# Laying out the samples' branch of a head anew in a two-layer hybrid decoder step

## What was changed

On GpSimd the key products of samples 0 to 3 now follow each other in step 0, those of 4 to 6 in step 2 and that of 7 in step 3; the gathers move with them (pages 4 to 7 in step 1, values from step 3 on). The low part of the next head's value weights is made in step 4 and not in step 1, but for the last head of a layer. VectorE's sums of products follow, and its minimum moves from step 4 to step 3. On TensorE the samples' sum is spread through bank 7 and not 6; the two transposes of the values swap banks; the small transpose of the next query comes behind the first third of the fill; in step 5 the two key transposes of the next head have fill matmuls between them; the second half of the samples' values moves from the end of step 6 into step 7, ahead of the last part of the fill. No instruction is added or removed.

```diff
--- before.py
+++ after.py
@@ -646,7 +646,7 @@
                           ).then_inc(bank_full[b], 1)
 
             def spread_sums(it):
-                b = claim(pe, ("sw", it), 6)
+                b = claim(pe, ("sw", it), 7)
                 pe.wait_ge(soft_sum_done, it + 1)
                 pe.matmul(bank[:, b, 0:16], ones, soft_sum, start=True, stop=True).then_inc(bank_full[b], 1)
 
@@ -765,9 +765,9 @@
                         elif not final:
                             scores(it + 1, 0)
                         turn_p(it, s, 0)
+                        take(fill, part)
                         if s == 7 and not final:
                             small_q(it + 1)
-                        take(fill, part)
                         if len(rounds(ORDER[s])) > 1:
                             turn_p(it, s, 1)
                         take(fill, part)
@@ -778,28 +778,31 @@
                         elif h:
                             turn_out(it - 1, QT_N - 1)
                         if s == 0:
-                            turn_v(it, 0, 7)
-                            turn_v(it, 1, 6)
+                            turn_v(it, 0, 6)
+                            turn_v(it, 1, 7)
                             small_v(it)
                             if h:
                                 turn_out(it - 1, QT_N)
                         if s == 4:
                             turn_minima(it)
+                        rest = counts[s] - 2 * part
                         if s == 5:
                             if not final:
                                 turn_k(it + 1, 0, 6)
+                            take(fill, rest - 4)
+                            rest = 4
+                            if not final:
                                 turn_k(it + 1, 1, 7)
-                        if s == 7 and not final:
-                            small_k(it + 1)
+                            sample_values(it, 0)
+                        if s == 7:
+                            if not final:
+                                small_k(it + 1)
+                            sample_values(it, 1)
                         if final and s == 0:
                             weigh(it, s)
-                        if s == 5:
-                            sample_values(it, 0)
-                        take(fill, counts[s] - 2 * part)
+                        take(fill, rest)
                         if s == 4:
                             spread_minima(it)
-                        if s == 6:
-                            sample_values(it, 1)
                         if s == 7:
                             sample_out(it, next(banks))
                         if not (final and s == 0):
@@ -1262,26 +1265,27 @@
                             rms(it - 1, QT_N - 1)
                             rms(it - 1, QT_N)
                         if s == 0:
-                            k_product(it, 0)
-                            k_product(it, 1)
+                            for n in range(4):
+                                k_product(it, n)
                         if s == 1:
                             load(it, 4)
-                            k_product(it, 2)
                             load(it, 5)
-                            k_product(it, 3)
-                            split_lo(l, U_V(h + 1))
+                            if final:
+                                split_lo(l, U_V(h + 1))
+                            load(it, 6)
+                            load(it, 7)
                         if s == 2:
-                            load(it, 6)
-                            k_product(it, 4)
-                            load(it, 7)
+                            for n in range(4, 7):
+                                k_product(it, n)
                         if s == 3:
-                            k_product(it, 5)
+                            k_product(it, 7)
                             load(it, 8)
-                            k_product(it, 6)
+                            load(it, 9)
                         if s == 4:
-                            k_product(it, 7)
-                            for n in (9, 10, 11):
-                                load(it, n)
+                            if not final:
+                                split_lo(l, U_V(h + 1))
+                            load(it, 10)
+                            load(it, 11)
                         if s == 5:
                             if not final:
                                 split_lo(l, U_K(h + 2))
@@ -1620,8 +1624,10 @@
                             if not final:
                                 take_k_tok(it + 1)
                             take_values(it, 0)
-                        if s == 7 and not final:
-                            take_small_k(it + 1)
+                        if s == 7:
+                            if not final:
+                                take_small_k(it + 1)
+                            take_values(it, 1)
                         if final:
                             for n in slices_in(s, FILL_OUT, NT * SLICE_OUT):
                                 split_hi(l, U_O + SLOTS + n)
@@ -1630,8 +1636,6 @@
                                 (take_k, take_q, take_v)[n // NT](it + 1, n % NT)
                             if s in (3, 5):
                                 split_hi(l, (U_K, U_Q)[s // 5](h + 2))
-                        if s == 6:
-                            take_values(it, 1)
                 it = l * N_HEADS + N_HEADS - 1
                 square(it, QT_N)
                 for n in range(sum(FILL_OUT) // (NT * SLICE_OUT), KC):
@@ -2137,10 +2141,11 @@
                         if final and s == 0:
                             for c in range(CHUNKS + 1):
                                 chunk_low(l, c)
-                        for b in ((0, 1), (2, 3), (4,), (5, 6), (7,), (), (), ())[s]:
+                        for b in ((0, 1), (2, 3), (4, 5), (6, 7), (), (), (), ())[s]:
                             k_sum(it, b)
+                        if s == 3:
+                            soft_minima(it)
                         if s == 4:
-                            soft_minima(it)
                             soft_least(it)
                             if not final:
                                 rope_k(it + 1)
```

## The program it belongs to

```python
def diff_core(q, k, v, q_pos, k_pos, lam):
    s = jnp.einsum('bqhcd,bkhcd->bhcqk', q, k).astype(F32) * (HEAD_DIM ** -0.5)
    mask = k_pos[None, :] <= q_pos[:, None]
    s = jnp.where(mask, s, -jnp.inf)
    p = jax.nn.softmax(s, axis=-1)
    a = p[:, :, 0] - lam * p[:, :, 1]
    return jnp.einsum('bhqk,bkhe->bqhe', a.astype(v.dtype), v)

def sample_attention(q, k, v, lam, *, pos, cache_k_l, cache_v_l, page_table):
    DB, T = q.shape[0], q.shape[1]
    past = page_table.shape[1] * cache_k_l.shape[1]
    k_past = cache_k_l[page_table].reshape(DB, past, N_HEADS, 2, HEAD_DIM)
    v_past = cache_v_l[page_table].reshape(DB, past, N_HEADS, VDIM)
    k_all = jnp.concatenate([k_past, k.astype(k_past.dtype)], axis=1)
    v_all = jnp.concatenate([v_past, v.astype(v_past.dtype)], axis=1)
    k_pos = jnp.arange(past + T, dtype=jnp.int32)
    return diff_core(q, k_all, v_all, pos, k_pos, lam)

def layer(x, pos, prev_pool, prev_conv, attend, lam_init, p):
    h = rms_norm(x, p['norm1_g'])
    proj = h @ p['w_in']
    ...
    q, k = rope(q, pos), rope(k, pos)
    ...
    o = attend(q, k, v, lam)
    attn_y = (rms_norm(o, p['subln_g']) * (1.0 - lam_init)).reshape(B, T, ATTN_W)
    x = x + jnp.concatenate([pool_y, attn_y.astype(pool_y.dtype)], axis=-1) @ p['w_out']
    f, new_conv = conv_ffn(rms_norm(x, p['norm2_g']), ...)
    return x + f, k, v, new_pool, new_conv
```

## Where the time went without the edit

| what | value |
| --- | --- |
| median of 3 runs | 2679.53 us (2674.64 to 2681.28) |
| the profiled execution's own time | 2683.66 us |
| its span in the profile | 2681.7 us |
| TensorE busy | 2510.6 us, 94% |
| TensorE's share of the chain that ended last | 82% |
| VectorE busy | 1415.7 us, 53% |
| ScalarE busy | 728.1 us, 27% |
| GpSimd busy | 792.7 us, 30% |
| granted TensorE clock, mean | 0.967 |

### Profiler output for the unedited kernel

The page is one execution under the profiler, slowest core; times in us unless marked ns, Lnnn a source line. Parts: engine busy times, 40 slices in busy tenths (PEclk is TensorE's granted clock), DMA queues, the critical chain, the costliest instruction groups (busy, mean ns, idle before and its releaser), DMA issues.

```text
span 2681.7 us, 40943 instructions
## 1 busy us (share of the span) xinstructions
PE 2510.6 (94%) x16378; PEld 2358.7 (88%) x16378; DVE 1415.7 (53%) x1917; ACT 728.1 (27%) x1385; POOL 792.7 (30%) x539
## 2 busy tenths in 40 slices
PE   7988879889999999999998889898999999999996
PEld 7877768889999999999897777788999999999996
DVE  6656455364444555554575555545544455555446
ACT  4234442331111111111143343324211111111114
POOL 2166545212212212212123566531221221221210
PEclk9989989999999999999999999899999999999997
DMA  4255553111111111111123555530211011111101
GB/s 155 91 159 172 161 182 107 48 48 48 41 42 36 47 47 47 47 47 67 40 60 127 163 156 160 168 94 10 71 42 44 34 47 47 47 47 47 47 24 64
DMA packets 79041, 210.23 MB, mean 78 GB/s; under 512 B 9354, under 2 KB 30626, under 8 KB 78672
## 3 DMA queue, kind: packets, MB, share of 16 engines
q1 hardware_dynamic: 58304, 140.50, 15.8%
q0 software_dynamic: 18496, 67.58, 8.0%
q10 hardware_dynamic: 2144, 0.79, 0.1%
HBM read 180.83 MB, written 20.01 MB: 75 GB/s over the span
## 4 chain that ended last, share of the span: by engine, by line
PE 82%; DVE 6%; issue 4%; ACT 4%; DMA 2%; POOL 2%; ACTq 0%; SPq 0%; DVEq 0%; POOLq 0%
PE bank L845 35%; PE bank L869 19%; PE bank L508 9%; PE bank L523 5%; PE bank L607 2%; PE bank L582 2%; DMA arena<-in_cache_v,idx 1%; PE bank L663 1%; PE bank L596 1%; PE bank L686 1%; PE bank L908 1%; DVE arena L1837 1%; POOL w_lo L1195 1%; ACT arena L1462 1%; POOL arena L1231 1%
## 5 line engine op out<-in xcount | busy, mean ns | idle before, releaser
L1311 POOL TENSOR_TENSOR w_lo<-w_raw,w_hi 128x1024 fp32r<-128x1024 f32 x126 | 310.5, 2464 | 1176.5 <-ACT w_hi L1659 1176.5
L2211 DVE TENSOR_TENSOR resid<-bank,resid 128x1032 f32<-128x1032 f32 x336 | 414.2, 1233 | 97.2 <-PE bank L869 97.2
L845 PE MATMUL bank<-act_hi,w_hi 128*128 128x344 f32 x2016 | 433.4, 323 | 3.7 <-DVE arena L2185 3.7
L845 PE MATMUL bank<-act_hi,w_lo 128*128 128x344 f32 x2016 | 427.6, 320 | 0.0
L845 PE MATMUL bank<-act_lo,w_hi 128*128 128x344 f32 x2016 | 426.7, 320 | 0.0
L845 PEld LDWEIGHTS bank<-act_hi,w_hi 128*128 128x128 f32 x2016 | 336.1, 189 | 7.6 <-issue 3.9
L845 PEld LDWEIGHTS bank<-act_hi,w_lo 128*128 128x128 f32 x2016 | 340.7, 189 | 0.0
L845 PEld LDWEIGHTS bank<-act_lo,w_hi 128*128 128x128 f32 x2016 | 338.1, 188 | 0.0
L869 PE MATMUL bank<-gate_hi,w_hi 128*128 128x344 f32 x1008 | 239.1, 346 | 14.8 <-DVE gate_lo L2205 8.6
L508 PE MATMUL bank<-act_hi,w_hi 128*128 128x344 f32 x672 | 223.8, 333 | 0.0
L508 PE MATMUL bank<-act_hi,w_lo 128*128 128x344 f32 x672 | 223.1, 332 | 0.0
(11 more groups left out here) (238 smaller groups left out, 3955.6 us busy)
## 6 DMA issues: line engine op xcount, KB each, us to landing
w_raw<-in_w_up SPq DMA_DIRECT2D x88, 512.0 KB, 3.6
w_raw<-in_w_down SPq DMA_DIRECT2D x44, 512.0 KB, 3.4
w_raw<-in_w_in SPq DMA_DIRECT2D x32, 512.0 KB, 3.6
out<-arena SPq DMA_DIRECT2D x22, 512.0 KB, 3.3
arena<-arena SPq DMA_DIRECT2D x64, 129.0 KB, 2.6
w_raw<-in_w_out SPq DMA_DIRECT2D x16, 448.0 KB, 4.3
mix_spill<-arena SPq DMA_DIRECT2D x12, 516.0 KB, 2.9
arena<-in_x_prompt SPq DMA_DIRECT2D x8, 512.0 KB, 10.8
```

The source lines that it names most:

```text
L845: ins = pe.matmul(grp(u[0])[:, t, :], w_of(w, l, n, k), x[:, k, cols(t)], start=(k == 0 and n_ == 0), stop=(k == KC - 1 and n_ == 2))
L1311: pool.tensor_tensor(w_lo[:, slot, :], w_raw[:, r % SLOTS, 0:1024], w_hi[:, slot, :].bitcast(F32), ALU.subtract).then_inc(w_lo_done, 1)
L2211: dve.tensor_tensor(tiles(resid[:, m, :]), grp(u[0]), tiles(resid[:, m, :]), ALU.add).then_inc(fg_free[u[0]], 1)
```

## Expected

TensorE was taken to set the head loop's time, with 82% of the chain that ended last. Terms 12.8 + 14.5 + 4.5 - 6 gave about 26 us gained: 2654 us, range 2636 to 2673, faster 0.86.

## Timing with the edit

Slower: a run takes 1.6% more time than it did.

The changed kernel took 2722.75 us (median of 4 runs, 2718.41 to 2726.16), the kernel before in the same runs 2680.41 us: ratio 1.0155, 95% interval 1.0141 to 1.0168. The change makes the kernel 42 us slower, where 26 us of gain was forecast. The profiled execution has a span of 2716.5 us (2681.7 before), TensorE's share of the chain that ended last fell from 82% to 72%, and GpSimd's rose from 2% to 6%.

The account below looks back on a forecast made before the run.

Parts of the forecast that it names:

- the chain that delays the rotation: Second head's sync queue: the low part's split follows the rms at 257.1, ends near 260.3, rotation starts near 261.5 us.
- The three waits of TensorE: TensorE's waits for the samples' minima (18.1 us), bank 6 (14.5 us) and gathers (12.8 us) go, together 45.4 us.
- how long the rotation takes to land: On VectorE in the second head, the rope, at 263.7 us before, would start one or two us later.
- the term for the late rotation: In each of the six heads with a successor, 1 us is lost: minus 6 us in the sum.
- where TensorE meets it: TensorE, 2.3 us earlier, meets the samples' delayed shift and sums from VectorE at the sums.
- The strongest way to be slower: Late rotation holds VectorE, delaying maxima and next exponentials: 6 us in six heads, 10 more, near 2690 us; slower 0.07.
- the second values as pure gain: TensorE's 12.8 us wait for gathers issued just before goes, as a step later they have landed; counted in full.
- The bunched key products: Four key products in a row hold GpSimd 9.5 us and delay one rms by about 3 us, mostly into slack.

## Review

### Why the prediction was wrong

The forecast was 26 us faster (2654 us, at most 2673); the kernel became 42 us slower, from 2680.4 to 2722.8 us. The main cause, shown by running it alone: making the low part of the next head's value weights in step 4 instead of step 1. With that one move added to the kernel before, it took 2737.1 us against 2680.5 (57 us slower); with that one move taken out of the changed kernel (the early low part, below), it took 2664.0 us. The low part (the small remainder of each weight, which GpSimd computes) has no reader that waits for it. Its end frees a raw weight slot, the load into that slot heads the in-order sync queue, and the rotation of the next head's keys stands behind that load. With the rotation put ahead of the load, and the low part as late as before, the kernel took 2660.5 us.

**Right: the chain that delays the rotation.** The prediction said that the rotation (the four moves between partitions that the rope of the next head's keys needs) would be issued near 261.5 us in the second head, behind the late low part: 4.4 us after GpSimd's part of a normalisation (its rms) that ran at 257.1 us. In the changed kernel this rms ran at 261.6 us, with the first head's own stop already behind it, and the rotation was issued 3.7 us after it, at 265.3. The three waits of TensorE that the change set out to remove did go: 18.1 us for the samples' minima, 14.5 us of the output transpose for a bank that the samples' weights held, 12.8 us of the second half of the samples' values for their gathers.

**Wrong: how long the rotation takes to land.** This is the step that failed: the term for the late rotation stood in the sum at 1 us in each of six heads, and it cost 59 us, 9.8 us a head. The prediction let the rope on VectorE start "one or two us later", which leaves 3 to 4 us from issue to landing. Measured were 9.7 us in the second head, and VectorE stood 9 to 11 us in each of six heads, 56.8 us in all. The rotation, four moves of 129 KB, shared the DMA engines with 512 KB of weights issued half a microsecond before it and with the value gathers. With the gathers moved away the rope started 5.9 us after the issue; with the weight load behind it as well, 4.2 us (five heads of six). The kernel before had the same traffic round its rotation, but 18.5 us between issue and rope in the second head, so nothing waited and no list of waits has this duration. Its trace had it in the landing times. The four moves of the second head (first line: when the first and the last were issued; second line: the time from issue to landing), in the kernel before and in the changed one:

```profile
L1012 SPq DMA_DIRECT2D arena<-arena x4: 512/594/607, 245.2 to 247.0; - x4
DMA to landing us min/median/max: 3.9/5.5/6.9
```

```profile
L1015 SPq DMA_DIRECT2D arena<-arena x4: 518/592/606, 265.3 to 267.1; - x4
DMA to landing us min/median/max: 5.5/6.6/7.9
```

The last of the four landed 8.7 us after the first was issued, where 3 to 4 us were assumed; in the six heads the slowest move of the four took 6.2 to 7.2 us. The assumed value fits a rotation without gathers around it: the kernel before has two such waits of VectorE, at the query of each layer's first head, and in the second layer the rope started 4.5 us after the issue at 1380.9 us:

```profile
DVE arena L1875 <- DMA arena<-arena: 9.5, 2, 5.0
```

The Trainium skill, "DMA: Bandwidth & Descriptors", section "Issuing engines are not separate DMA queues", states that transfers started by the sync engine and by GpSimd end up on the same 16 DMA engines and interleave there. By that rule a move from the sync queue slows down under GpSimd's gathers, and these runs agree: 9.7 us with them, 5.9 us without.

**Wrong: where TensorE meets it.** The prediction had TensorE meet the late samples' branch at the spreading of the sums, deep in step 5, at 1 us a head. It meets it at the first transpose of the probabilities in step 5, ahead of all of that step's fill: that transpose claims bank 6, the samples' minima lie in bank 6 until VectorE has shifted the scores, and the shift stands behind the rope. In the second head the transpose waited 9.56 us. The strongest way to be slower that the prediction named (chance of slower 0.07) had the stop of VectorE right, but at 6 us in each of six heads and through the maxima and exponentials of the next step, and ended near 2690 us. The kernel before told this too: the same wait was there three times, 0.3 us at the longest, so in those heads TensorE reached the bank just before it was freed. There was no slack for a later rope, and TensorE was about to arrive 2.3 us earlier (18.1 us of waiting for the minima in 8 heads). With the early low part put back the wait is 1.7 us in six heads, against 59.4 us.

**What the stop cost beyond its length.** TensorE's granted clock in the second head of the changed kernel, in stretches of two microseconds (columns: length, busy time of PE, PEld, DVE, ACT, POOL, granted clock, DMA share, GB/s):

```profile
266.00:268.00 2.00, 2.00 (x17) 1.94 (x16) 0.00 (x0) 0.46 (x1) 0.95 (x1) 1.00 0.91 285
268.00:270.00 2.00, 2.00 (x15) 1.14 (x13) 0.00 (x0) 0.00 (x0) 0.00 (x0) 1.00 1.03 308
270.00:272.00 2.00, 0.02 (x1) 0.00 (x0) 0.00 (x0) 0.00 (x0) 0.00 (x0) 1.00 1.00 259
272.00:274.00 2.00, 0.00 (x0) 0.00 (x0) 0.00 (x0) 0.00 (x0) 0.00 (x0) 0.89 0.62 154
274.00:276.00 2.00, 0.00 (x0) 0.00 (x0) 0.96 (x1) 0.00 (x0) 0.00 (x0) 0.50 0.05 21
...
280.00:282.00 2.00, 2.00 (x9) 2.00 (x8) 1.44 (x4) 1.62 (x6) 1.70 (x3) 0.50 0.92 209
282.00:284.00 2.00, 2.00 (x9) 2.00 (x9) 1.27 (x4) 0.56 (x2) 1.39 (x1) 0.55 0.18 41
284.00:286.00 2.00, 1.54 (x12) 1.35 (x11) 0.76 (x5) 0.37 (x1) 0.00 (x0) 1.00 0.71 229
```

and four of the fill matmuls behind the stop:

```profile
282.29 0.49 PE L508 MATMUL bank<-act_hi,w_hi 128*128 128x344 f32 x1
282.57 0.49 PE L508 MATMUL bank<-act_hi,w_lo 128*128 128x344 f32 x1
...
284.38 0.32 PE L508 MATMUL bank<-act_hi,w_hi 128*128 128x344 f32 x1
284.54 0.32 PE L508 MATMUL bank<-act_hi,w_lo 128*128 128x344 f32 x1
```

During the stop the clock falls from 1.00 (2.4 GHz) to 0.50 (1.2 GHz), and the fill matmuls after it follow each other at 0.29 us instead of 0.157 us: 12 of them, some 1.6 us in this head (12 x 0.13). But over the whole kernel this does not add up: TensorE's busy time is 2492.5 us in the changed kernel and 2493.4 us with the early low part put back, so what the clock takes behind the stops comes back elsewhere; where is open. The time in which TensorE is not busy is 224.0 us against 166.4, 57.6 us more, where the spans differ by 56.7 us. So the cost of the late low part, as far as these two executions show it, is the time that TensorE stands still.

**Wrong: the second values as pure gain.** The prediction counted 12.8 us of gain for moving the second half of the samples' values from the end of step 6 into step 7. This step of the prediction failed too: the term was a loss. The wait for the gathers did vanish, but with the early low part in both, the kernel took 2664.0 us with this move and 2645.8 us without it: the move loses 18 us. With it, TensorE waits 12.4 us at the next head's scores, because it now reaches them while VectorE is still at the rope of the next query, a time that the wait for the gathers and the values' matmuls covered before. And the next head's key gathers, which wait for these values, start later, so the rms behind them is late and the last head's output transpose waits 7.8 us at the longest and not 3.4. That is 12.4 and 8.2 us against 12.8, 8 us net, and smaller waits add some 7 us. In the profiled executions TensorE's busy time is the same with and without the move (2493.4 and 2494.1 us), so its clock is not the reason; the 3 to 4 us that are left are not itemised.

**The bunched key products and the rest.** The prediction let four key products in a row hold GpSimd 9.5 us and cost almost nothing. They held it 9.3 us, and no run has them alone; a bound is that the kernel with them, but with the early low part and the second values in step 6, is the fastest of all, 35 us faster than the kernel before (ratio 0.9861, 0.9845 to 0.9877). Its list of waits lacks the 18.1 us at the minima and the 14.5 us at the samples' weights, 32.6 us together, but that is not where the whole gain comes from. Between the profiled executions the span fell by 36.4 us (2681.7 to 2645.3). TensorE's time that is not busy fell by 19.9 us (171.1 to 151.2): part of the 32.6 us came back as other waits, the largest 7.4 us at the output transpose for VectorE, which itself waits 52.8 us for GpSimd's rms and not 30.3. The other 16.5 us are busy time (2510.6 to 2494.1), with a mean granted clock of 0.974 and not 0.967. That the shorter waits are why the clock is higher is not shown, and the parts of this rest were not run one by one. The Trainium skill, "Perfetto Trace Analysis", section "Matmuls", advises independent matmul groups to rotate through different PSUM banks (banks of the accumulator memory), so that the evacuation of one overlaps the next. The trace agrees in both directions: the samples' sums moved from bank 6 to bank 7 and the 14.5 us of waiting went; the samples' minima stayed in bank 6, and through it TensorE was stopped for 59.4 us.

**The accounts.** Late low part: +59 us. Second values in step 7: +18 us. All else: -35 us. The three add up to +42 us, which is the measured loss: they are differences between medians along one path, and only the late low part was also tried from the other end (+57 us on the kernel before).

### What to carry to other kernels

When an instruction is moved because nobody seems to need its result, look for what its end frees (here a buffer slot) and what stands behind that in an in-order queue; a queue that serves two purposes ties them together, and reordering two of its entries gave back all of the loss. A short wait in the list (0.3 us, three times) is not a small cost but a place with no slack: whatever comes later there is paid in full. A transfer that nobody waits for has no duration in any list of waits, but the trace has its time from issue to landing (here 8.7 us for the four moves together, where 3 to 4 were assumed): read it before its slack is spent. A wait that is removed is not a gain of its length: 32.6 us of waits went and the standing time fell by 20 us, and a wait of 12.8 us had been covering two others.

### What was not expected of the hardware

Four moves of 129 KB between partitions took 4.2 us from issue to use on otherwise idle DMA engines (five heads of six; 6.0 us in the first), 5.9 us with 512 KB of weights issued just ahead, and 9.7 us with gathered pages in flight besides; in the changed kernel the DMA engines were busy 0.91, 1.03 and 1.00 of the time in the three stretches between 266 and 272 us, at 259 to 308 GB/s.
